# Selecting tokens of y with short float32 products over ordered columns

**Profile.** The page is one execution under the profiler, slowest core; times in us unless marked ns, Lnnn a source line. Parts: engine busy times, 40 slices in busy tenths (PEclk is TensorE's granted clock), DMA queues, the critical chain, the costliest instruction groups (busy, mean ns, idle before and its releaser), DMA issues.

```text
span 979.5 us, 16548 instructions; the slowest of 8 cores (967.4 to 979.5 us)
## 1 busy us (share of the span) xinstructions
PE 898.5 (92%) x6707; PEld 845.0 (86%) x6707; DVE 615.0 (63%) x1113; ACT 463.7 (47%) x813; POOL 89.1 (9%) x129
## 2 busy tenths in 40 slices
PE   5999978799999889999999999989999796879998
PEld 4878878799998589999999999979898575679998
DVE  7999887476657626555555533466753726458884
ACT  3954433456655434333333323354433547377763
POOL 1000000000004041000000000000000572600000
PEclk9888989999999899999999989998999899788889
DMA  9634332757543032333433353454434829179991
GB/s 284 190 97 82 50 44 36 220 163 251 175 139 125 1 115 92 124 134 140 145 140 129 124 189 135 145 197 153 167 130 172 271 109 321 44 239 316 319 301 45
DMA packets 31675, 153.13 MB, mean 156 GB/s; under 512 B 4004, under 2 KB 12948, under 8 KB 15632
## 3 DMA queue, kind: packets, MB, share of 16 engines
q1 hardware_dynamic: 29296, 141.38, 44.7%
q0 software_dynamic: 1920, 10.44, 3.1%
q10 hardware_dynamic: 384, 0.26, 0.1%
HBM read 145.29 MB, written 2.59 MB: 151 GB/s over the span
## 4 chain that ended last, share of the span: by engine, by line
PE 69%; DVE 7%; ACT 3%; issue 2%; SPq 1%; DMA 1%; POOL 1%; DVEq 0%; ACTq 0%
PE ps L506 19%; PE ps L508 19%; PE ps L507 19%; PE ps L1968 3%; DVE round L484 2%; ACT round L478 2%; PE ps L1574 2%; SPq L1179 1%; PE ps L2341 1%; PE ps L1492 1%; PE ps L1193 1%; POOL round L493 1%; PE ps L2369 1%; DVE arena L791 1%; PE ps L1203 1%
## 5 line engine op out<-in xcount | busy, mean ns | idle before, releaser
L506 PE MATMUL ps<-round,round 128*128 128x356 f32 (+4 forms) x1368 | 430.3, 315 | 26.8 <-DVE round L484 13.9
L508 PE MATMUL ps<-round,round 128*128 128x356 f32 (+4 forms) x1368 | 424.6, 310 | 0.0
L507 PE MATMUL ps<-round,round 128*128 128x356 f32 (+4 forms) x1368 | 424.5, 310 | 0.0
L484 DVE TENSOR_TENSOR round<-arena,round 128x2048 fp32r<-128x2048 f32 (+1 forms) x104 | 233.8, 2250 | 121.9 <-ACT round L478 121.2
L506 PEld LDWEIGHTS ps<-round,round 128*128 128x128 f32 (+2 forms) x1368 | 248.2, 181 | 36.1 <-DVE round L484 12.7
L478 ACT ACTIVATE round<-arena 128x2048 fp32r<-128x2048 f32 (+1 forms) x116 | 218.0, 1881 | 110.0 <-PE ps L508 100.4
L507 PEld LDWEIGHTS ps<-round,round 128*128 128x128 f32 (+2 forms) x1368 | 248.3, 182 | 3.1
L508 PEld LDWEIGHTS ps<-round,round 128*128 128x128 f32 (+2 forms) x1368 | 248.5, 182 | 2.5
L493 POOL TENSOR_TENSOR round<-arena,round 128x256 fp32r<-128x256 f32 x96 | 72.0, 750 | 73.3 <-ACT round L478 31.7
L607 PE MATMUL ps<-arena 128*128 128x256 f32 x256 | 63.5, 412 | 12.2 <-ACT arena L550 12.2
L607 PEld LDWEIGHTS ps<-arena 128*128 128x128 f32 x256 | 52.6, 208 | 20.6 <-issue 12.4
(11 more groups left out here) (327 smaller groups left out, 920.6 us busy)
## 6 DMA issues: line engine op xcount, KB each, us to landing
arena<-in_wstream SPq DMA_DIRECT2D x116, 1024.0 KB, 5.2
arena<-in_wstream SPq DMA_DIRECT2D x8, 768.0 KB, 5.8
arena<-arena SPq DMA_DIRECT2D x64, 64.0 KB, 2.8
arena<-in_xu SPq DMA_DIRECT2D x1, 2112.0 KB, 20.8
arena<-in_memT SPq DMA_DIRECT2D x2, 1024.0 KB, 9.0
arena<-in_skT POOLq DMA_DIRECT2D x1, 1792.0 KB, 8.4
arena<-in_sv POOLq DMA_DIRECT2D x1, 1792.0 KB, 11.0
xT<-in_xT SPq DMA_DIRECT2D x1, 1424.0 KB, 8.3
```

The source lines that it names most:

```text
L484: nc.vector.tensor_tensor(w_lo(n)[:, 0:t], raw(n)[:, 0:t], w_hi(n)[:, 0:t].bitcast(F32), ALU.subtract) \
L506: t.matmul(out, hi1, hi2, start=start, stop=False)
L507: t.matmul(out, hi1, lo2, start=False, stop=False)
L508: return t.matmul(out, lo1, hi2, start=False, stop=stop)
```

**Timings so far.**

| what | value |
|---|---|
| time, median of 3 runs | 976.64 us (976.37 to 977.0) |
| the profiled execution: its time | 981.27 us |
| the profiled execution: its span, slowest core | 979.5 us |
| TensorE busy | 898.5 us (92%) |
| VectorE busy | 615.0 us (63%) |
| ScalarE busy | 463.7 us (47%) |
| GpSimd busy | 89.1 us (9%) |
| chain of waits that ended last: TensorE, VectorE, ScalarE | 69%, 7%, 3% |

**Reference program.**

```python
h[t] = a * h[t-1] + B u[t]            # complex, 64 groups of 16 channels, 64 states
y    = real(C h) + d_skip * u         # (tokens, 1024)
g    = gelu(y)
out  = g * sigmoid(g @ w_glu + b_glu)
x    = x + out
# then memory cross-attention and SwiGLU; layer 1 has dilated window attention
```

**Patch.**

- The tokens of each core are put in another order: by their step within the chunk, so that products of a step need only some stretches of columns. `steps_of_columns` takes the union over the cores, since all run one program.
- `yb` stays float32 and is multiplied by the unrounded `sel` in full float32, one product for each stretch, all of a half group in one bank: one item `yT` for each half in place of two.
- The split into high and low comes behind the selection: ScalarE copies the selected y rounded (`y_hi`), VectorE subtracts it from the bank.
- `yb` has two buffers; the pads to 96 rows and the rounding of `sel` are gone.
- On VectorE the split of `yb`, which stood ahead of `v_states(k + 1)`, is replaced by `v_yT(k)` behind it.

```diff
@@ -52,6 +52,7 @@
 
 
 NK, NQ = 40, 88
+NKL = 21
 NR = NK + NQ
 NO = 224
 T = NR + DS + NO
@@ -67,14 +68,44 @@
 def tokens_of(core):
 
     r, late = core % 4, core // 4
+    step = lambda t: (t % CH // 4, sorted({0, 1, 2, 3} - {r}).index(t % 4) if t % 4 != r else -1, t)
+    low = lambda x: [t for t in x if t % CH < 4]
+    high = lambda x: [t for t in x if t % CH >= 4]
     if late:
-        res = list(range(r, SEQ, 4))
+        keys = [t for t in range(r, SEQ, 4) if t < SPLIT_AT]
+        keys = low(keys)[:NKL] + high(keys)[:NK - NKL]
+        own = [t for t in range(r, SEQ, 4) if t not in keys]
         first = SPLIT_AT - P
         other = [t for t in range(first - 12, SEQ) if t % 4 != r][-NO:]
-        return res, other
-    own = list(range(r, SPLIT_AT, 4))
-    rest = [t for t in range(SPLIT_AT) if t % 4 != r]
-    return rest[:NK] + own, rest[NK:]
+    else:
+        own = list(range(r, SPLIT_AT, 4))
+        rest = sorted((t for t in range(SPLIT_AT) if t % 4 != r), key=step)
+        n = len(rest) // 6
+        keys = []
+        for i, w in enumerate((7, 7, 7, 7, 6, 6)):
+            keys += rest[n * i:n * i + w]
+        other = [t for t in rest if t not in keys]
+    return keys + high(own) + low(own), sorted(other, key=step)
+
+
+def steps_of_columns():
+
+    found = [set() for _ in range(T)]
+    for core in range(CORES):
+        res, other = tokens_of(core)
+        for c, t in list(enumerate(res)) + list(enumerate(other, NR + DS)):
+            found[c].add(t % CH)
+    for c in range(DS):
+        found[NR + c].add(c)
+    runs = []
+    for s in range(CH):
+        for c in range(T):
+            if s in found[c]:
+                if runs and runs[-1][0] == s and runs[-1][2] == c:
+                    runs[-1] = (s, runs[-1][1], c + 1)
+                else:
+                    runs.append((s, c, c + 1))
+    return runs
 
 
 
@@ -318,8 +349,7 @@
                 plan_four("K", k + 2, (0, 1))
                 plan_four("W", k + 2)
             for f in range(2):
-                for i in range(2):
-                    item("yT", k, f, i)
+                item("yT", k, f)
         for m in range(KT):
             item("glu", m)
             if m % 2:
@@ -473,7 +503,7 @@
             elif hi_no[n] >= 5:
                 await_full(L.e, ("Y", NB - 1, 3))
             else:
-                await_full(L.e, ("yT", NB - 1, 1, 1))
+                await_full(L.e, ("yT", NB - 1, 1))
             t = tiles_of(n)
             L.did(nc.scalar.activation(w_hi(n)[:, 0:t], raw(n)[:, 0:t], ACT.Copy), "w_hi")
 
@@ -723,12 +753,10 @@
         Dd = X.take(G)
         blkid = X.take(GC)
 
-        sel = nc.alloc_sbuf_tensor_at("sel_r", [P, KT * T], F32R, offset=at["mK1"])[:].rearrange("p (s t) -> p s t", s=CH)
-        sel_raw = nc.alloc_sbuf_tensor_at("sel_raw", [P, KT * T], F32, offset=at["mK1"])[:] \
+        sel = nc.alloc_sbuf_tensor_at("sel", [P, KT * T], F32, offset=at["mK1"])[:] \
                     .rearrange("p (s t) -> p s t", s=CH)
-        yb = A(HI_AT[0], CH * 256, "p (s n) -> p s n", s=CH)
-        yb_lo = A(HI_AT[0], CH * 256, "p (s n) -> p s n", r=True, s=CH)
-        yb_hi = A(HI_AT[1], CH * 256, "p (s n) -> p s n", r=True, s=CH)
+        yb = [A(HI_AT[i], CH * 256, "p (s n) -> p s n", s=CH) for i in range(2)]
+        SEL_RUNS = steps_of_columns()
         yhi = A(Y0, KT * T, "p (k t) -> p k t", r=True, k=KT)
         ylo = A(Y0 + KT * T, KT * T, "p (k t) -> p k t", r=True, k=KT)
 
@@ -753,12 +781,6 @@
             for i in range(2):
                 L.settle()
                 L.did(nc.gpsimd.tensor_tensor(braw[:, i], braw[:, i], grow, ALU.mult), "b_gained")
-
-        def a_pads(L, j):
-
-            zeros = ones[64:NYR, 0:1].unsqueeze(2).to_broadcast([NYR - 64, CH, 256])
-            await_full(L.e, ("kv", 0, j))
-            L.did(nc.scalar.activation((yb_lo if j == 6 else yb_hi)[64:NYR], zeros, ACT.Copy, scale=0.0), "pads_ready")
 
         def vec(L):
             v = nc.vector
@@ -1089,28 +1111,15 @@
                                            b[0:64].rearrange("p (q n) -> p q n", q=4)[:, :, GC:], ACT.Copy), "taps_copied")
 
         def a_gelu(L, k):
-            if k >= 1:
-                for f in range(2):
-                    for i in range(2):
-                        landed(L.e, ("yT", k - 1, f, i))
-            else:
-                L.e.wait_ge(S("pads_ready"), 2)
             for f in range(2):
+                if k >= 2:
+                    landed(L.e, ("yT", k - 2, f))
                 half = slice(P * f, P * f + P)
                 for i in (2 * f, 2 * f + 1):
                     b = full(L, ("Y", k, i))
                     free(L, ("Y", k, i), nc.scalar.activation(
-                        yb[0:NY, :, half].rearrange("p s (g r c) -> p g s r c", g=4, r=2)[:, :, :, i % 2],
+                        yb[k % 2][0:NY, :, half].rearrange("p s (g r c) -> p g s r c", g=4, r=2)[:, :, :, i % 2],
                         b[0:NY, :].rearrange("p (g s c) -> p g s c", g=4, s=CH), ACT.Gelu_apprx_tanh))
-                L.settle()
-                L.did(nc.scalar.activation(yb_hi[0:NY, :, half], yb[0:NY, :, half], ACT.Copy), "yb_hi")
-
-        def v_yb(L, k):
-            for f in range(2):
-                half = slice(P * f, P * f + P)
-                L.e.wait_ge(S("yb_hi"), 2 * k + f + 1)
-                L.did(nc.vector.tensor_tensor(yb_lo[0:NY, :, half], yb[0:NY, :, half], yb_hi[0:NY, :, half].bitcast(F32),
-                                              ALU.subtract), "yb_lo")
 
         def a_yT(L, k):
 
@@ -1119,9 +1128,15 @@
                     await_full(L.e, ("mkT", 0, j))
                 L.e.wait_ge(S("mk_out"), 16 * 4)
             for f in range(2):
-                for i, dst in enumerate((yhi, ylo)):
-                    b = full(L, ("yT", k, f, i))
-                    free(L, ("yT", k, f, i), nc.scalar.activation(dst[:, 2 * k + f], b[:, 0:T], ACT.Copy))
+                b = full(L, ("yT", k, f))
+                L.did(nc.scalar.activation(yhi[:, 2 * k + f], b[:, 0:T], ACT.Copy), "y_hi")
+
+        def v_yT(L, k):
+            for f in range(2):
+                b = full(L, ("yT", k, f))
+                L.e.wait_ge(S("y_hi"), 2 * k + f + 1)
+                free(L, ("yT", k, f), nc.vector.tensor_tensor(ylo[:, 2 * k + f], b[:, 0:T], yhi[:, 2 * k + f].bitcast(F32),
+                                                              ALU.subtract))
 
         def pe_q(pe, k):
             pe.wait_ge(S("qb_ready"), k + 1)
@@ -1210,15 +1225,16 @@
 
 
 
-            pe.wait_ge(S("sel_ready"), 1)
+            if k == 0:
+                pe.wait_ge(S("ld_sel"), 16)
             for f in range(2):
-                pe.wait_ge(S("yb_lo"), 2 * k + f + 1)
-                for i, y in enumerate((yb_hi, yb_lo)):
-                    b = fill(pe, ("yT", k, f, i))
-                    for s in range(CH):
-                        ins = nc.tensor.matmul(b[:, 0:T], y[0:NYR, s, P * f:P * f + P], sel[0:NYR, s, :], start=(s == 0),
-                                               stop=(s == CH - 1))
-                    filled(("yT", k, f, i), ins)
+                for i in range(2):
+                    landed(pe, ("Y", k, 2 * f + i))
+                b = fill(pe, ("yT", k, f))
+                for n, (s, c0, c1) in enumerate(SEL_RUNS):
+                    ins = nc.tensor.matmul(b[:, c0:c1], yb[k % 2][0:NY, s, P * f:P * f + P], sel[0:NY, s, c0:c1],
+                                           start=(n == 0), stop=(n == len(SEL_RUNS) - 1), skip_group_check=True)
+                filled(("yT", k, f), ins)
 
         def v_final(L):
 
@@ -1362,8 +1378,7 @@
 
         def pe_glu(pe):
             for f in range(2):
-                for i in range(2):
-                    landed(pe, ("yT", NB - 1, f, i))
+                landed(pe, ("yT", NB - 1, f))
             for j in range(4):
                 n = UNO[("glu", j)]
                 await_split(pe, n)
@@ -2584,7 +2599,7 @@
                     load_kv(sp, 2)
                 sp.dma_start(dst, a["par"][:, f:f + w]).then_inc(S(sem), 16)
             load_kv(sp, 3)
-            sp.dma_start(sel_raw[0:NYR], a["sel"].rearrange("p (s t) -> p s t", s=CH)).then_inc(S("ld_sel"), 16)
+            sp.dma_start(sel[0:NYR], a["sel"].rearrange("p (s t) -> p s t", s=CH)).then_inc(S("ld_sel"), 16)
             for j in range(4, 7):
                 load_kv(sp, j)
             toeplitz(sp, 0)
@@ -2655,8 +2670,6 @@
             a_kv(L, 0, 2)
             key_turned(L, 0, 0, True)
             a_uroot(L)
-            L.e.wait_ge(S("ld_sel"), 16)
-            L.did(nc.scalar.activation(sel[0:NYR], sel_raw[0:NYR], ACT.Copy), "sel_ready")
             a_taps(L, 0)
             a_kv(L, 0, 3)
             key_turned(L, 0, 1, True)
@@ -2667,11 +2680,9 @@
             a_kv(L, 0, 5)
             key_turned(L, 0, 3, True)
             a_kv(L, 0, 6)
-            a_pads(L, 6)
             a_turned(L, 1)
             a_taps(L, 1)
             a_kv(L, 0, 7)
-            a_pads(L, 7)
```

(2 more changed lines are left out.)

**Estimate beforehand.** TensorE was taken to bound most of the kernel, but Toeplitz DMAs the state-space stage. No TensorE gain, +0.5 us for Y, +2.9 for GLU and -0.5 for ScalarE summed to +2.9 us: 979.5 us, range 974.5 to 986.0.

**Effect.** Slower: a run takes 6.0% more time than it did.

The changed kernel took 1045.13 us in the median of 4 runs (1033.72 to 1107.99), beside 976.82 us for the kernel before. Two of the four ran in a slower state, with a lower granted clock on some cores, and the ratio of 1.0598 (95% interval 1.0565 to 1.0631) is that of the other two. The profiled execution after took 1033.72 us, its span was 1031.9 us. In the profiles some cores are granted a TensorE clock of 0.81 for stretches of 15 to 90 us and more, other cores in each run and also where the programs are alike, so whole times of different runs are compared only roughly.

What follows compares the result with a forecast made beforehand.

Steps and rivals of the forecast that it cites:

- slower by 2.9 us: Whole kernel: the sum of the terms, +2.9 us, for 979.5 us; chances slower 0.55, same 0.20, faster 0.25.
- About 65 ns a record, 24 us in all, so no gain on TensorE: Selection on TensorE: about 184 products, 368 records at 65 ns, 24 us, against 24.5 us before; no gain.
- TensorE has waits to spare in this stage, as a step begins when the Toeplitz DMAs have landed: State-space stage: TensorE is not the bound; each step begins when the Toeplitz DMAs of the one before have landed.
- Y begins half a rotation earlier, but the taps stand behind the subtraction: near equal, +0.3 us a step: Start of Y: about 1.5 us earlier, but taps wait for VectorE's subtraction; +0.3 us a step, +0.5 in all.
- GLU starts 2.9 us later, as VectorE subtracts and makes the final states before it splits: End of the stage: VectorE's new order makes GLU start near 196.0 instead of 193.0, +2.9 us.
- ScalarE's removed work, -0.5 us: ScalarE: work removed earlier (rounding y and the selection, pads) counted as -0.5 us.
- The strongest way to the other side: records of 45 ns: Selection ends before Toeplitz DMAs land, Y steps 1.7 us earlier, lead-in some 4 us shorter: 972.0 us; faster 0.25.

**Why the prediction was wrong.**

It said slower by 2.9 us. The size did not hold: 58 us were lost by the ratio (1.0598, 1.0565 to 1.0631). The way held mostly by luck, as it was forecast from a late start of GLU that brought some 2 us. The main cause is the selection itself. It was cut into 368 short float32 records (two for each product), each of which loads 128 stationary columns again (112 ns at 2.4 GHz, with 1 moving column as with 64), and while they ran the granted clock fell to 1.2 GHz (213 ns). On core 2 TensorE's time in the selections went from 23.3 to 63.9 us, and GLU, from which on nothing changed, began 49.7 us later. Of the 48.4 us lost between the first selection and GLU, 26.3 came back when the same 368 records were widened to 128 columns, with which the clock held on this core.

- **About 65 ns a record, 24 us in all, so no gain on TensorE.** This step failed. It was read from products with 66 moving and 64 stationary columns, of which two run side by side at 34 ns a record, and took a record on all of the array to cost as much as such a pair. With 64 stationary columns in the selection too, the records started 58 ns apart; with 128, 112 ns. At full clock the term was 42 us, not 24, as the run with the stretches widened to 128 columns showed.
- **The clock was taken as it stood before.** That was left out of the sum, and on core 2 it is the larger part. TensorE was busy throughout the short products and still granted 0.63 to 0.65 on average. With the same 368 records widened to 128 columns the clock stayed at 1.00 there and the stretch from the first selection to GLU became 26.3 us shorter.
- **TensorE has waits to spare in this stage, as a step begins when the Toeplitz DMAs have landed.** On core 2 it had 12.8 us of waits between the first selection and GLU, and only the Y of the last group waited for these DMAs (1.30 us). The longer selection did not vanish in them: with it the waits were 14.7 us, now for VectorE.
- **Y begins half a rotation earlier, but the taps stand behind the subtraction: near equal, +0.3 us a step.** The order of events was right: Y waits 3.71 us for subtraction, taps and half the inputs, twice. But the step rested on a selection of 6 us a group; it took 16. With only VectorE's subtraction moved behind the next inputs, and the last one behind the GLU split, the stretch to GLU became 13.1 us shorter, with the selection as slow as before.
- **GLU starts 2.9 us later, as VectorE subtracts and makes the final states before it splits.** VectorE did these in that order (235.78 to 240.08 us on core 2), and TensorE's wait ahead of GLU grew from 2.92 to 5.16 us, by 2.2. The mechanism was right; it was counted from the weights' arrival, while the end of the selection now decides.
- **ScalarE's removed work, -0.5 us.** Core 2 begins its first selection at 119.9 in place of 118.6 us, and at 117.2 to 119.7 in three runs that changed only the selection's stretches and one that halved its stationary columns; a gain of 0.5 us can't be told from that spread.
- **The strongest way to the other side: records of 45 ns.** With 128 stationary columns the median was 112 ns at 2.4 GHz; only with 64 of them did it fall to 58, so this rival never came near.

The two profiled spans, each of its slowest core, differ by 52.4 us, those of core 2 by 50.0. The slowest after, core 5, was granted 0.81 from 30 to 120 us and began its first selection at 126.4 us, in place of 120.3; why it was granted less there stays open.

**What to carry to other kernels.**

Price a short product by its stationary load times its records (two for full float32), not by its columns: with 128 stationary columns 1 moving column cost as much as 64 (112 ns at full clock), and 128 hardly more (114 ns). Cutting a product to the columns that matter pays only while the moving columns, not the load, set its time; here 8 long float32 products with three times the columns beat 23 short ones by 28 us on core 2. Then look at the granted clock in the stretch, for a busy TensorE does not show that it runs at its full one.

**What the runs showed of the hardware.**

- The granted clock fell with TensorE never idle: 16.09 us busy of 16.10, clock 0.63. With 128 moving columns in every record it stayed at 1.00 on cores 2 and 3, and on the others, many at 0.81 from before, it never reached 0.50 in the selections. With 64 stationary columns and short moving ones it fell to 0.71 to 0.79 on core 2.
- After such a stretch the next work pays too: straight behind it the first Y products took 6.38 us, behind a selection at full clock 3.66. A wait of 3.7 us does the same: behind it they took 5.34 to 6.26 us at a granted 0.58 to 0.68, though the selection ahead of the wait had run at 1.00.
- A record's spacing at three granted clocks, 128 stationary and up to 64 moving columns in full float32: 112 ns at 1.0, 133 ns at 0.81, 213 ns at 0.5.
